# Ten of stage A's tiles as high and low halves, and three convolution tiles by ScalarE and GpSimd, in an eight-core decoder step

## The edit

Five chunks of stage A (tiles 6 to 15) are split like those of the later stages, in two slots of the split ring, and h is split too: its high rows by ScalarE, its low rows by GpSimd, its float16 rows by VectorE. VectorE adds the two halves of each such tile from PSUM into a row, and ScalarE evacuates that row. The convolution of feature tiles 5, 6 and 7 leaves VectorE: ScalarE multiplies each tap's products during V and U (5 behind a V tile, 4 behind a U tile) into five rows of eight products, and GpSimd adds those. VectorE convolves tiles 0 and 1, then 2, 3 and 4. The loads of ws, bs and their masks move behind stage A, that of p behind GATES (the taps take its place until then). The mean of v stands ahead of tile 31 instead of 32.

```diff
+EARLY_SPLIT = (3, 4, 5, 6, 7)
+EARLY_SLOTS = (2, 3)
...
-AUX_AT = {"v_mean": 32, "v_var": 36, "turn0": 42, "turn1": 42, "turn2": 43,
+AUX_AT = {"v_mean": 31, "v_var": 36, "turn0": 42, "turn1": 42, "turn2": 43,
...
-    return stage in SPLIT_STAGES
+    return stage in SPLIT_STAGES or c in EARLY_SPLIT
...
+def slot_of(q):
+    return EARLY_SLOTS[q % 2] if q < N_EARLY else (q - N_EARLY) % SPLIT_SLOTS
+def earlier_split(q):
+    return max((p for p in range(q) if slot_of(p) == slot_of(q) and (p < N_EARLY) == (q < N_EARLY)), default=None)
+EARLY_HIGH_AT = (3, 5, 6, 8, 10)
...
+SIDE_TILES = (5, 6, 7)
+DVE_TILES = tuple(k for k in range(KD) if k not in SIDE_TILES)
+TAP_GROUP, PROD_ROWS = 8, 5
+SIDE_GROUPS = -(-TAPS // TAP_GROUP)
+SIDE_SUMS = SIDE_GROUPS - 1 + 3
...
+            if j in EARLY_TILES:
+                return early_summed, EARLY_TILES.index(j) + 1
...
-            for i in range(SCALED, 2 * KD):
+            for i in range(SCALED, EARLY_TILES[0]):
                 product("A", i, lambda k: h[:, k, :], W,
                         lambda k, i=i: pe.wait_ge(h_done, k // X_PIECE + 1) if i == SCALED else None)
+            pe.wait_ge(h_lo_done, KD // X_PIECE)
+            pe.wait_ge(h_16_done, 1)
+            for i in EARLY_TILES:
+                split_product("A", i, lambda k: h_hl[:, k].rearrange("p s t -> p (s t)"), lambda k: h_16[:, k, :], None, W)
...
-                        act.wait_ge(vn_done, KB)
-                    elif q < SPLIT_SLOTS:
-                        act.wait_ge(gb_done, 4)
-                    else:
-                        act.wait_ge(*chunk_used(SPLIT[q - SPLIT_SLOTS]))
+                    earlier = earlier_split(q)
+                    if earlier is not None:
+                        act.wait_ge(*chunk_used(SPLIT[earlier]))
+                    elif q >= N_EARLY:
+                        act.wait_ge(*((vn_done, KB) if slot_of(q) < 2 else (gb_done, 4)))
...
+            def make_products():
+                for n, k in enumerate(SIDE_TILES):
+                    for tap in range(TAPS):
+                        group, at = divmod(tap, TAP_GROUP)
+                        if tap == 0:
+                            act.wait_ge(glu_done, 2 * (k + 1))
+                        if n == 0 and tap == 0:
+                            act.wait_ge(taps_loaded, 16)
+                            act.wait_ge(hist_placed, 1)
+                        earlier = SIDE_GROUPS * n + group - PROD_ROWS
+                        if at == 0 and earlier >= 0:
+                            tile, row = divmod(earlier, SIDE_GROUPS)
+                            act.wait_ge(side_added, SIDE_SUMS * tile + (row or SIDE_SUMS))
+                        dst, src, w = product_row(n, group)[:, at, :], glu[:, k, tap:tap + CHUNK], taps[:, k, tap:tap + 1]
+                        if tap == 0:
+                            made = act.activation(dst, src, ACT.Identity, scale=w, bias=taps[:, k, TAPS:TAPS + 1])
+                        else:
+                            made = act.activation(dst, src, ACT.Copy, scale=w)
+                        if at == TAP_GROUP - 1 or tap == TAPS - 1:
+                            made.then_inc(products_made, 1)
+                        yield
+            products = make_products()
+            def side_products(count):
+                for _ in range(count):
+                    next(products, None)
             for i in range(KD):
                 for part, (dst, func, bias, made) in enumerate(((sig, ACT.Sigmoid, B_GATE, sig_done), (lin, ACT.Identity, B_LIN, lin_done))):
                     j = FIRST["A"] + 2 * i + part
-                    if j < SCALED:
-                        act.wait_ge(scaled, j + 1)
+                    if j in EARLY_TILES:
+                        act.wait_ge(early_summed, EARLY_TILES.index(j) + 1)
+                        act.activation(dst[:, i, :], early_row(j), func, bias=col(bias, i), scale=DOWN).then_inc(made, 1)
                     else:
-                        done(j)
-                    act.activation(dst[:, i, :], bank(j, W), func, bias=col(bias, i)).then_inc(made, 1)
-                if i == 1:
+                        if j < SCALED:
+                            act.wait_ge(scaled, j + 1)
+                        else:
+                            done(j)
+                        act.activation(dst[:, i, :], bank(j, W), func, bias=col(bias, i)).then_inc(made, 1)
+                    if j in (1, 2):
+                        for q in (2 * j - 2, 2 * j - 1):
+                            rows = slice(q * X_PIECE, (q + 1) * X_PIECE)
+                            act.wait_ge(h_done, q + 1)
+                            act.activation(h_hl[:, rows, 0, :], h[:, rows, :], ACT.Copy).then_inc(h_hi_done, 1)
+                    high_parts(HIGH_AFTER.get(j, []))
...
+                if i == KB - 1:
+                    act.wait_ge(window_copied, 2)
+                    act.dma_start(io["window"], window_rows).then_inc(glu_stored, 16)
+                else:
+                    side_products(5)
...
+                side_products(4)
+            act.wait_ge(side_added, SIDE_SUMS * len(SIDE_TILES))
...
+            act.wait_ge(conv_step, TAPS * len(DVE_TILES))
+            act.wait_ge(samp_conv, DEC_S + 2)
+            act.wait_ge(products_made, SIDE_GROUPS * len(SIDE_TILES))
+            act.dma_start(pt[:, :, :], io["p"]).then_inc(p_loaded, 16)
...
+            def add_products(n, group):
+                k, count = SIDE_TILES[n], min(TAP_GROUP, TAPS - group * TAP_GROUP)
+                sums, row, step = product_row(n, 0), product_row(n, group), SIDE_SUMS * n + group
+                pool.wait_ge(products_made, SIDE_GROUPS * n + group + 1)
+                if group > 1:
+                    pool.wait_ge(side_added, step - 1)
+                pool.tensor_tensor(sums[:, 0:count, :], sums[:, 0:count, :], row[:, 0:count, :], ALU.add).then_inc(side_added, 1)
+                if group == SIDE_GROUPS - 1:
+                    pool.wait_ge(side_added, step)
+                    pool.tensor_tensor(sums[:, 0:4, :], sums[:, 0:4, :], sums[:, 4:8, :], ALU.add).then_inc(side_added, 1)
+                    pool.wait_ge(side_added, step + 1)
+                    pool.tensor_tensor(sums[:, 0:2, :], sums[:, 0:2, :], sums[:, 2:4, :], ALU.add).then_inc(side_added, 1)
+                    pool.wait_ge(side_added, step + 2)
+                    pool.tensor_tensor(conv[:, k, 0:CHUNK], sums[:, 0, :], sums[:, 1, :], ALU.add).then_inc(side_added, 1)
...
+                if i == 0:
+                    for q in range(KD // X_PIECE):
+                        rows = slice(q * X_PIECE, (q + 1) * X_PIECE)
+                        pool.wait_ge(h_hi_done, q + 1)
+                        pool.tensor_tensor(h_hl[:, rows, 1, :], h[:, rows, :], h_hl[:, rows, 0, :].bitcast(F32), ALU.subtract).then_inc(h_lo_done, 1)
...
+            for n in range(len(SIDE_TILES)):
+                for group in range(1, SIDE_GROUPS):
+                    add_products(n, group)
+                if n == 0:
...
+            dve.wait_ge(h_done, KD // X_PIECE)
+            dve.tensor_scalar(h_16[:, :, :], h[:, :, :], F16_MAX, -F16_MAX, ALU.min, ALU.max).then_inc(h_16_done, 1)
...
-            def convolve(pair, a0, a1):
-                for tap in range(a0, a1):
-                    for i in (2 * pair, 2 * pair + 1):
-                        step = 2 * TAPS * pair + 2 * tap + i % 2
-                        src, w = glu[:, i, tap:tap + CHUNK], taps[:, i, tap:tap + 1]
-                        if tap == 0:
-                            dve.wait_ge(glu_done, 2 * (i + 1))
-                            dve.tensor_scalar(sums[:, i, :], src, w, taps[:, i, TAPS:TAPS + 1], ALU.mult, ALU.add).then_inc(conv_step, 1)
-                        else:
-                            dve.wait_ge(conv_step, step - 1)
-                            dst = conv[:, i, 0:CHUNK] if tap == TAPS - 1 else sums[:, i, :]
-                            dve.scalar_tensor_tensor(out=dst, in0=src, scalar=w, in1=sums[:, i, :],
-                                                     op0=ALU.mult, op1=ALU.add).then_inc(conv_step, 1)
-            for pair in range(3):
-                convolve(pair, 0, TAPS)
...
+            def convolve(k, count):
+                row = sums[:, DVE_TILES.index(k), :]
+                for _ in range(count):
+                    step, tap = last_step.get(k, (0, -1))
+                    tap += 1
+                    src, w = glu[:, k, tap:tap + CHUNK], taps[:, k, tap:tap + 1]
+                    if tap == 0:
+                        dve.wait_ge(glu_done, 2 * (k + 1))
+                        dve.tensor_scalar(row, src, w, taps[:, k, TAPS:TAPS + 1], ALU.mult, ALU.add).then_inc(conv_step, 1)
+                    else:
+                        dve.wait_ge(conv_step, step)
+                        dst = conv[:, k, 0:CHUNK] if tap == TAPS - 1 else row
```

(145 more changed lines are left out.)

6 lines of the change are left out of this document (removed).

## What the kernel has to compute

```python
def _layer(x, conv_prev, p_l, g_mix, w_in, b_in, conv_w, conv_b, ln_a_g, ln_a_b, w_a_out, ...):
    h = _rmsnorm(x, g_mix)
    z = h @ w_in + b_in
    a_lin = z[..., :C_A]
    a_gate = z[..., C_A:2 * C_A]
    zb = z[..., 2 * C_A:2 * C_A + 2 * C_B]
    ...
    glu = a_lin * jax.nn.sigmoid(a_gate)
    conv_in = jnp.concatenate([conv_prev, glu], axis=1)
    ya = _depthwise_causal_conv(conv_in, conv_w, conv_b)
    ya = jax.nn.silu(_layernorm(ya, ln_a_g, ln_a_b)) @ w_a_out
    zb = jax.nn.gelu(zb)
    u = zb[..., :C_B]
    v = _layernorm(zb[..., C_B:], ln_v_g, ln_v_b)
    yb = (u * _chunk_spatial_mix(v, w_s, b_s)) @ w_b_out
    m = jax.nn.sigmoid(g_a) * ya + jax.nn.sigmoid(g_b) * yb
    x = x + m @ w_o
    hf = _rmsnorm(x, g_ffn)
    x = x + jnp.square(jax.nn.relu(hf @ w_ff1)) @ w_ff2
    gate = jax.nn.sigmoid(_rmsnorm(x, g_ple) @ w_ple_gate + b_ple_gate)
    return x + gate * (p_l @ w_ple), ...
```

## Baseline

| | |
|---|---|
| time, median of 3 runs | 296.29 us (295.32 to 298.32) |
| profiled execution: its time, its span | 295.23 us, 293.5 us |
| TensorE matmul busy | 284.2 us (97%) |
| VectorE busy | 249.9 us (85%) |
| ScalarE busy | 164.5 us (56%) |
| GpSimd busy | 57.5 us (20%) |
| DMA | 87.16 MB, mean 297 GB/s |

### Its profile

The page is one execution under the profiler, slowest core; times in us unless marked ns, Lnnn a source line. Parts: engine busy times, 40 slices in busy tenths (PEclk is TensorE's granted clock), DMA queues, the critical chain, the costliest instruction groups (busy, mean ns, idle before and its releaser), DMA issues.

```text
span 293.5 us, 6598 instructions; the slowest of 8 cores (292.5 to 293.5 us)
## 1 busy us (share of the span) xinstructions
PE 284.2 (97%) x2634; PEld 279.2 (95%) x2634; DVE 249.9 (85%) x568; ACT 164.5 (56%) x302; POOL 57.5 (20%) x91
## 2 busy tenths in 40 slices
PE   8899999999999999999999999999999999999991
PEld 8899999999999999999999999999999999999991
DVE  1559999999999856959488789999999999994894
ACT  3422123222358535939154795776868688866483
POOL 1021422000000022000046370362623110121000
PEclk9999999999999999999999999999999999999998
DMA  6999999999999999999999999999999999995001
GB/s 168 314 326 327 319 340 334 348 327 354 325 334 320 384 262 291 298 294 316 318 333 328 320 313 333 324 343 313 337 338 324 338 339 332 345 341 202 0 3 74
DMA packets 13711, 87.16 MB, mean 297 GB/s; under 512 B 1648, under 2 KB 2416, under 8 KB 3824
## 3 DMA queue, kind: packets, MB, share of 16 engines
q1 hardware_dynamic: 12240, 83.70, 86.5%
q10 hardware_dynamic: 1440, 3.04, 3.2%
HBM read 85.13 MB, written 1.60 MB: 296 GB/s over the span
## 4 chain that ended last, share of the span: by engine, by line
DVE 48%; PE 38%; ACT 7%; DMA 3%; issue 1%; POOL 1%; ACTq 0%; DVEq 0%; POOLq 0%
DVE acc L889 17%; DVE w_lo L940 15%; PE acc L456 14%; PE acc L431 14%; PE acc L464 7%; DMA x<-x_in 3%; DVE halves L1047 3%; DVE relu L1052 2%; ACT vn L671 2%; ACT w_hi L622 2%; DVE f L933 1%; PE acc L575 1%; DVE vsq L828 1%; PE aux L511 1%; DVE rstd L846 1%
## 5 line engine op out<-in xcount | busy, mean ns | idle before, releaser
L431 PE MATMUL acc<-h,weights_ring 128*128 128x132 f32 (+1 forms) x832 | 100.3, 280 | 0.0
L431 PEld LDWEIGHTS acc<-h,weights_ring 128*128 128x128 f32 x832 | 99.4, 189 | 0.0
L940 DVE SCALAR_TENSOR_TENSOR w_lo<-weights_ring,w_hi 128x1024 f16<-128x1024 f32 x80 | 98.0, 1266 | 1.4 <-ACT w_hi L622 1.4
L622 ACT ACTIVATE w_hi<-weights_ring 128x1024 fp32r<-128x1024 f32 x80 | 79.7, 1047 | 10.2 <-PE acc L464 7.3
L889 DVE SCALAR_TENSOR_TENSOR acc<-glu,taps,acc 128x128 f32<-128x128 f32 x232 | 60.6, 351 | 0.0
L456 PE MATMUL acc<-f_hl,w_hi 128*128 128x264 f32 x256 | 35.4, 290 | 0.2 <-DVE f L933 0.2
L456 PE MATMUL acc<-xg_hl,w_hi 128*128 128x264 f32 x224 | 33.9, 293 | 0.2 <-DVE relu L1052 0.2
L456 PEld LDWEIGHTS acc<-f_hl,w_hi 128*128 128x128 f32 x256 | 32.2, 189 | 0.4 <-POOL f_hl L797 0.4
L456 PEld LDWEIGHTS acc<-xg_hl,w_hi 128*128 128x128 f32 x224 | 28.8, 189 | 0.4 <-DVE relu L1052 0.4
L797 POOL TENSOR_TENSOR f_hl<-f,f_hl 128x264 fp32r<-128x264 f32 x16 | 19.1, 1194 | 34.1 <-ACT f L731 34.1
L431 PE MATMUL acc<-gate_b,weights_ring 128*128 128x132 f32 x160 | 19.1, 278 | 0.0
(11 more groups left out here) (131 smaller groups left out, 345.0 us busy)
## 6 DMA issues: line engine op xcount, KB each, us to landing
weights_ring<-weights_in SPq DMA_DIRECT2D x77, 1024.0 KB, 14.5
weights_ring<-first_tiles_in SPq DMA_DIRECT2D x4, 512.0 KB, 9.7
v_out<-vn ACTq DMA_DIRECT2D x1, 792.0 KB, 9.9
wm<-ws_t_in ACTq DMA_DIRECT2D x1, 512.0 KB, 9.7
bs_p<-bs_p_in ACTq DMA_DIRECT2D x1, 512.0 KB, 17.9
x<-x_in SPq DMA_DIRECT2D x1, 324.0 KB, 4.1
x<-x_in ACTq DMA_DIRECT2D x1, 324.0 KB, 8.3
y_out<-m SPq DMA_DIRECT2D x1, 264.0 KB, 2.1
```

Of the source, the lines that this page charges most:

```text
L431: last = pe.matmul(bank(j, n), w, operand(k), start=k == 0, stop=k == depth - 1)
L622: act.activation(high, raw, ACT.Copy, scale=UP).then_inc(w_hi_done, 1)
L940: dve.scalar_tensor_tensor(out=lower, in0=raw, scalar=UP, in1=high.bitcast(F32), op0=ALU.mult, op1=ALU.subtract).then_inc(w_lo_done, 1)
```

## Timing with the edit

New time over old: 1.020, so slower.

The changed kernel took 301.99 us (301.8 to 302.11) against 296.13 us in the same comparison; the ratio is 1.020, with a 95% interval of 1.017 to 1.023. The forecast was 294.5 us with a range up to 299.2. The profiled execution's slowest core has a span of 300.4 us (before: 293.5).

The account below looks back on a forecast made before the run. The prediction took TensorE to set the time where the change acts. Its terms, -3.9 us from stage A's split, +1.3 us of waits there and +0.8 us at the transposes, summed to -1.8 us: 294.5 us, range 291.6 to 299.2.

Parts of the forecast that it names:

- Stage A gives 3.9 us, less 1 to 1.5 us of waits: Stage A: splitting ten output tiles takes 3.9 us off TensorE; waits at tiles 6 to 9 cost about 1 to 1.5 us.
- VectorE ends a few microseconds less loaded: VectorE loses 93 taps (24 us), gains ten low halves at 1.2 us and ten sums of 0.45 us.
- ScalarE's products run it late, 0.5 to 1 us at the transposes: V and U: 93 products, about 32 us, make ScalarE late in U; transposes waiting for vn cost TensorE 0.5 to 1 us.
- The strongest way to the other side: GpSimd's 2.7 us additions free product rows late, vn comes 6 us late, TensorE waits at transposes: 299 us; slower by over 1%: 0.23.
- Weights arrive ahead of TensorE: Stage A and the native projections behind it: TensorE is busy in practically all of every stretch, with weights there before it.

## Afterwards

### Why the prediction was wrong: two engines that were counted one by one hold each other up

The main cause: GpSimd's additions of products run in the very stretch in which VectorE sums v over its tiles, and the additions of that sum have two inputs in SBUF. Beside GpSimd's additions the sum took 7.4 us instead of 2.2 us. TensorE stood 6.43 us for the mean of v, and then ran at the lower clock (granted 0.50) for 5.6 us, so that five tiles took 11.5 instead of 9.0 us. From 3.4 us ahead of the kernel before at tile 30 it came to 5.2 us behind at tile 36. With the same additions, but the sum made by an instruction with one SBUF input, TensorE waited 1.87 us, and the median span of a core fell from 299.1 us to 294.5 to 295.4 us (the kernel before: 292.9 to 293.2); with the additions cut to one column it was 291.5 us and the time 294.75 us, where the changed kernel takes 301.99.

How the rows show it: the first addition of the sum began at 68.29 us, 0.2 us after a GpSimd addition of 2.35 us had begun, and ended at 71.27, 0.84 us after that one's end; alone it takes 0.98. It stood, and then ran. Each of the three behind it ended 0.2 to 0.4 us after a GpSimd addition did. It goes the other way too: with a sixth row of products VectorE's first addition began 0.13 us ahead of a GpSimd addition and took its 0.98 us, and that GpSimd addition took 3.07 us instead of 2.36. VectorE's other instructions divide by their inputs. The scaling of v by its inverse deviation, with two SBUF inputs, took 3.92 us beside a GpSimd addition, instead of 1.81:

```profile
91.07 2.35 POOL L879 TENSOR_TENSOR prod<-prod 128x1024 f32<-128x1024 f32 x1 [2.92 <-ACT prod L705]
91.17 3.92 DVE L1070 TENSOR_TENSOR vt<-vt,rstd 128x1584 f32<-128x1584 f32 x1
```

The taps, whose running sum lies in PSUM, were not slowed (74 of them between 42 and 63 us, part of them beside GpSimd's additions, took 340 to 346 ns each; the mean before was 351), nor was the reduction (3.06 us beside an addition, 3.07 alone). The Trainium skill, "SBUF — State Buffer", section "Who interferes with whom", says that a VectorE instruction with two SBUF inputs contends with a GpSimd instruction that reads SBUF, that the port pair the two engines share is an exclusive lock, with issue order deciding who blocks, and that a VectorE instruction with at most one SBUF input outside the two-port modes does not contend. All of these rows agree.

The prediction's steps:

- **Stage A gives 3.9 us, less 1 to 1.5 us of waits.** This held, a little too cautious on the waits. A split tile of eight weight blocks follows the one before after 1.81 us, 226 ns a block against an estimate of 228; TensorE waited 0.5 us, and tile 30 ended 3.4 us earlier. With the split alone the span was 290.3 us against 292.9.
- **VectorE ends a few microseconds less loaded.** This is the step that failed: VectorE and GpSimd were each counted alone, at the durations of instructions that ran with the other idle, and the forecast's sum (-3.9 + 1.3 + 0.8 us) put their meeting at nothing. VectorE's busy time did not fall (251.3 us against 249.9); 5.2 us of the slowed sum and 2.1 us of the slowed scaling of v are in it. The 24 us of taps that it was freed of came back as GpSimd work beside these instructions, and the sum lies on the one chain that TensorE waits for there: 6.43 us of standing and 2.5 us at the lower clock, for which the forecast has no term.
- **ScalarE's products run it late, 0.5 to 1 us at the transposes.** About right: with all products and almost no additions the span was 0.9 to 1.2 us above the split alone, with a wait of 1.95 us at the transposes (0.4 before). A product took 0.29 us of ScalarE (five in 1.46 us).
- **The strongest way to the other side: additions free the product rows too late, ScalarE stands twice, vn comes 6 us late, 299 us.** GpSimd was the right engine, and vn did come 6.1 us late (95.13 against 88.99 us), but by another road. ScalarE stood once, for 2.2 us; with a sixth row that wait went, the last rows of v came 2.1 us earlier, and the sum beside the additions still took 7.0 us. Its 299 us held no price for the sum, nor for the lower clock behind a long wait.
- **Weights arrive ahead of TensorE.** True of the kernel before, less so of a faster one: with the split alone one core had ScalarE waiting 5.5 us for a chunk at 147 us, and its span was 293.3 us where the others had 289.9 to 290.6; what held up the slowest core of the other execution (294.0 us) is not known. Even without the side convolution the slowest core's time was 295.0 to 295.8 us, where the kernel before took 295.3 to 295.7 beside it: the gain that the other cores show is not the metric's.

Added up, in spans: the split -2.6 us (290.3 against 292.9 beside it); the products on ScalarE about +1; GpSimd's additions about +7.6, of which the slowed sum and the clock behind it are at least 3.7 (299.1 - 295.4). The reduction in its place is 0.9 us longer than undisturbed additions, so the sum's true share is larger. Of the wait of 6.43 us itself 7.4 - 2.2 = 5.2 us are the sum's slowing, by an estimate from these rows, and 1.2 us the late last rows of v. How the rest of the 7.6 us divides between ScalarE's wait of 2.2 us for a row, the slowed scaling of v and that longer reduction was not parted.

### What to carry to other kernels

Work that is moved from VectorE to GpSimd is not off VectorE if VectorE has instructions with two SBUF inputs at that time: look at which of them stand on a chain that TensorE waits for, and give these one input in PSUM or a form with one SBUF input, or keep GpSimd idle there. Price a wait of TensorE of several microseconds by more than its length, since the clock behind it may be halved (here 6.4 us of waiting, and 2.5 us more). And when a stage is made faster, ask whether the weight stream is still ahead on the worst core, since that core is the time.

### What the runs showed of the hardware that I had not expected

- VectorE additions of two SBUF inputs stretched from 0.98 to 2.98 us beside a GpSimd addition of 2.35 us, and GpSimd's additions are held up in turn: one of 1,024 elements that began 0.13 us behind a VectorE addition took 3.07 instead of 2.36 us.
- A reduction over 12 tiles with a strided view of 1,584 elements took 3.06 us; one of 992 elements in order took 1.19 us.
- The lower clock did not follow each wait: behind 1.87 us the granted clock stayed at 1.00 from 72 to 80 us, behind 1.95 us it did so on one core and read 0.50 from 72 to 74 us on another, and behind the 2.26 us wait at the transposes it stayed at 1.00 on one core and read 0.57 from 98 to 102 us on another.
